# 192 keys, constants made on the chip, and indirect loads that skip rows, in a two-layer diffusion step on eight cores

## The chip, the cores and the metric

The kernel runs as one program on the 8 cores of one Trainium2 chip. Each core has a matmul engine (PE), a vector engine (DVE), an activation engine (ACT), a GpSimd engine (POOL) and a sync engine (SP, here only an issuer of transfers), and 16 DMA engines that all queues of the core share. Nothing is exchanged between the cores. The metric is device time in microseconds of the slowest core. Cores 0 to 3 are one die, cores 4 to 7 the other.

## The reference

One inference step, two layers, on two groups of tokens that don't meet: a context of 128 tokens and a latent grid of 4 rows by 64 columns. All is float32, the width is 1024.

```python
def _layer(x, mods, params, attend):
    h = _rmsnorm(x, g1) * (1 + sc1) + sh1
    a_in, a_b, a_c, p_in, q, k, v = jnp.split(h @ w_in_l, IN_SPLITS, axis=-1)
    y_attn, ctx_kv = attend(q, k, v)
    y = jnp.concatenate([_short_conv(a_in, a_b, a_c, conv_l),
                         _multi_pool(p_in, pool_w_l, pool_s_l), y_attn], axis=-1)
    x = x + gt1 * (y @ w_out_l)
    h = _rmsnorm(x, g2) * (1 + sc2) + sh2
    x = x + gt2 * _peer(h, wq_l, sk_l, u_l, v_l)
```

The six modulation vectors per layer come from a linear map of SiLU(c). Attention has 8 heads of 64. In the context group every token attends to the context. In the latent group a token attends to the 16 columns around its own in all 4 rows, with a learned bias, and to 128 cached keys and values. `_peer` picks, for each token and each of 8 heads, 16 of 16,384 experts by two rounds of top-k, gathers a row u and a row v of each, and adds gelu(u.x) times gate times v. The outputs are both groups' tokens after a final norm, and the context's keys and values of both layers.

## The kernel before, in words

**Split.** Cores 0 and 4 hold the context, each half of its tokens at the end; the other six hold a range of grid columns in all 4 rows (cores 2, 3, 6, 7: 13 columns, cores 1 and 5: 6). In layer 0 each core computes a wider set of 128 own rows (its columns and a halo of 8 to the left and 7 to the right; rows beyond that are not needed), so that layer 1 finds its neighbours on the core; in layer 1 it has 64 own rows. Keys and values are computed on each core for 256 tokens in layer 0 (two blocks of 128, `NBK`) and 128 in layer 1, and 128 cached ones come after them (`KEYS` 384 and 256). On a context core the cached columns are masked by a large negative number.

**Transfers.** The weights are 92 tiles of 1 MB, in one order written out by `stream` (L108), that SP loads into a ring of 8 (`wring`, L354 to L364). SP issues a tile when the one that held its place has been used, and the first tile of layer 1's input projection also waits here:

```python
            if tile == ("in", 1, 0):
                sp.wait_ge(u_dot.sem, rnd(0, ROUNDS[0] - 2))
```

ACT issues the condition row, the vectors, the input `xs` and a block of constants `cst` (L756 to L759). POOL issues the cached keys and values, the pooling weights and the bias after six of the eight first modulation tiles have been used (L378 to L385), fills the cached columns of the bias (L394), stores the context's keys and values by indirect DMAs whose row numbers lie out of bounds on every core but core 0 (L449, L453), and gathers the experts (L476).

**Constants.** `cst` has 1,814 columns of 128 floats: the identity, seven one-hot selections (which input row each halo segment, own row or routed row takes), masks and reciprocal counts, and a few single columns.

**Layer.** DVE multiplies the modulation tiles with SiLU(c) (`modulate`, L940). ACT and DVE norm the input, PE transposes it (L520) and selects the segments (L522), DVE and ACT evacuate with the modulation (L794, L1083). PE projects keys, queries and values (L547, L576), then per head the scores (L594, L595), one eighth of the remaining projections, the transposed probabilities and the output; DVE adds the bias and takes the maximum (L1106), where it waits for the bias. Convolution and pooling run on POOL. After the output projection (L645), the norm and the transposes come the query projections (L676), the routing on DVE, and the rounds: 128 in layer 0 and 64 in layer 1. In a round POOL gathers one expert's u and v, 8 KB a row, for up to 128 rows into one of 8 slots (rows whose index is out of bounds are skipped), DVE takes the dot product (L1202), ACT applies gelu and the gate and makes a scaled selection (L899 to L905), PE adds the values (L718), and that frees the slot. The last modulation tiles of a layer are loaded and used during its rounds.

## Time and profile before

| | |
|---|---|
| runs | 845.78, 847.20, 850.45 us, median 847.2 |
| profiled execution, its own time | 844.63 us |
| its span, slowest core (0) | 842.8 us |
| PE, DVE, ACT, POOL busy on core 0 | 73%, 60%, 33%, 36% |
| core 0 moves | 306.39 MB, mean 364 GB/s |
| weights (queue q1) / all of POOL's transfers (q0), core 0 | 96.61 MB / 207.11 MB |
| core 3 moves | 276.00 MB, mean 328 GB/s |
| core 1 moves | 217.31 MB, mean 270 GB/s |

The span is that of one execution, from the first to the last instruction of a core; the time of an execution is that of the whole program. A DMA share is the mean busy share of the core's 16 DMA engines, a rate what they moved. In slices the span is cut into 40 equal parts, 21 us each.

### The profile page before, as it was taken

To read this page: it belongs to the slowest core of one execution; us is meant where nothing else is said; L and a number is where in the kernel's file an instruction comes from. 1 tells how busy PE (TensorE), PEld (TensorE's weight loads), DVE (VectorE), ACT (ScalarE), POOL (GpSimd) and SP (SyncE) were. 2 spreads that over 40 slices of the span, in tenths; PEclk is the share of its full clock that TensorE was granted. 3 is DMA by queue.
4 is the path that set the end of the run, shared out by engine and by line. 5 is a ranking of instruction groups with operands and counts; after the bars stand their busy time and mean duration, and the time that the engine had idled before them with its cause. 6 is when DMAs were issued, how large, how long until landed. Compare 5 with 4: busy or idle time off the path is not lost.

```text
span 842.8 us, 7662 instructions; the slowest of 8 cores (804.9 to 842.8 us)
## 1 busy us (share of the span) xinstructions
PE 618.5 (73%) x2278; PEld 318.2 (38%) x2278; DVE 502.7 (60%) x1202; ACT 280.9 (33%) x799; POOL 306.9 (36%) x272
## 2 busy tenths in 40 slices
PE   1489988676778887877777776678787766766675
PEld 0368877553224332422222222257675420101120
DVE  3733682835565776666766744462465587667844
ACT  1221231323234343434343433241122343434343
POOL 4100093132343444344544444020094344444530
PEclk9999999878899999999999999989787986576686
DMA  8999999999999999999999999899999899999994
GB/s 258 335 330 336 335 330 343 332 344 374 370 371 371 392 383 385 384 387 381 397 368 399 387 395 358 308 320 368 322 315 412 330 422 420 420 421 422 421 421 174
DMA packets 43035, 306.39 MB, mean 364 GB/s; under 512 B 4977, under 2 KB 5105, under 8 KB 6258
## 3 DMA queue, kind: packets, MB, share of 16 engines
q0 software_dynamic: 29152, 207.11, 63.5%
q1 hardware_dynamic: 13328, 96.61, 33.2%
q10 hardware_dynamic: 514, 2.19, 0.8%
q8 instruction: 18, 0.29, 0.1%
q14 instruction: 23, 0.19, 0.1%
HBM read 304.57 MB, written 1.31 MB: 363 GB/s over the span
## 4 chain that ended last, share of the span: by engine, by line
DMA 50%; PE 26%; DVE 10%; issue 5%; ACT 5%; POOL 3%; SPq 0%; POOLq 0%; DVEq 0%; PEldq 0%
DMA gring<-in_uv_dram,idx 23%; DMA gring_mix<-in_uv_dram,idx 21%; PE ps L547 7%; PE ps L718 7%; DMA wring<-in_ada_t_dram 4%; DVE wring L943 3%; PE ps L645 2%; DMA wring<-in_in_t_dram 2%; PE ps L676 2%; PE ps L576 2%; DVE gring_mix L1202 1%; DVE gring L1202 1%; ACT diag L905 1%; POOL gring L476 1%; PE ps L497 1%
## 5 line engine op out<-in xcount | busy, mean ns | idle before, releaser
L718 PE MATMUL ps<-gring,diag 128*128 128x512 f32 (+1 forms) x480 | 227.2, 721 | 93.0 <-ACT diag L905 92.9
L1202 DVE CUSTOM_DVE_ANT_0 gring<-gring,h 128x1024 f32<-128x1024 f32 x120 | 147.4, 1229 | 133.8 <-DMA gring<-in_uv_dram,idx 133.2
L476 POOL DMA_INDIRECT gring<-in_uv_dram,idx x120 | 141.5, 1179 | 202.4 <-PE ps L718 158.8
L718 PE MATMUL ps<-gring_mix,diag 128*128 128x512 f32 (+1 forms) x288 | 132.5, 721 | 47.2 <-ACT diag L905 46.7
L718 PEld LDWEIGHTS ps<-gring,diag 128*128 128x128 f32 (+1 forms) x480 | 67.9, 189 | 248.0 <-ACT diag L905 199.8
L943 DVE CUSTOM_DVE_ANT_0 wring<-wring,c_b 128x1024 f32<-128x1024 f32 x96 | 116.8, 1245 | 52.8 <-DMA wring<-in_ada_t_dram 52.5
L899 ACT ACTIVATE act_h<-hid 128x1 f32<-128x1 f32 x192 | 38.9, 203 | 298.6 <-DVE hid L1202 298.3
L476 POOL DMA_INDIRECT gring_mix<-in_uv_dram,idx x72 | 87.0, 1209 | 105.5 <-PE ps L718 94.2
L1202 DVE CUSTOM_DVE_ANT_0 gring_mix<-gring_mix,h 128x1024 f32<-128x1024 f32 x72 | 88.7, 1233 | 60.9 <-DMA gring_mix<-in_uv_dram,idx 60.3
L718 PEld LDWEIGHTS ps<-gring_mix,diag 128*128 128x128 f32 (+1 forms) x288 | 40.0, 187 | 133.9 <-ACT diag L905 105.4
L547 PE MATMUL ps<-hT,wring 128*128 128x128 f32 (+4 forms) x512 | 78.1, 310 | 6.2 <-DMA wring<-in_in_t_dram 3.7
L547 PEld LDWEIGHTS ps<-hT,wring 128*128 128x128 f32 x512 | 71.2, 200 | 12.7 <-issue 5.0
L905 ACT ACTIVATE diag<-cst,wgt 128x128 f32<-128x128 f32 (+1 forms) x192 | 73.6, 383 | 6.3
L901 ACT ACTIVATE wgt<-act_h,gates 128x1 f32<-128x1 f32 x192 | 56.5, 294 | 6.2
L676 PE MATMUL ps<-wring,h2T 128*128 128x256 f32 (+1 forms) x256 | 49.4, 423 | 1.1 <-ACT h2T L849 1.1
L405 POOL TENSOR_SCALAR yT<-br,vec 128x128 f32<-128x128 f32 (+1 forms) x4 | 5.0, 1248 | 117.9 <-DVE br L1128 117.9
L676 PEld LDWEIGHTS ps<-wring,h2T 128*128 128x128 f32 (+1 forms) x256 | 36.8, 184 | 12.6 <-issue 4.6
L520 PE MATMUL ps<-cst,xn 128*128 128x128 f32 x24 | 6.8, 340 | 24.4 <-ACT xn L787 24.4
L576 PE MATMUL ps<-wring,hT 128*128 128x256 f32 x96 | 21.7, 383 | 2.5 <-DMA wring<-in_in_t_dram 1.8
L645 PE MATMUL ps<-wring,yT 128*128 128x256 f32 (+1 forms) x128 | 22.4, 396 | 0.5 <-PE ps L645 0.5
L816 ACT ACTIVATE pr<-pr,stat 128x384 f32<-128x384 f32 (+1 forms) x16 | 9.0, 562 | 37.1 <-DVE stat L1110 37.1
L576 PEld LDWEIGHTS ps<-wring,hT 128*128 128x128 f32 x96 | 17.9, 190 | 5.8 <-DMA wring<-in_in_t_dram 2.4
(170 smaller groups left out, 568.1 us busy)
## 6 DMA issues: line engine op xcount, KB each, us to landing
wring<-in_ada_t_dram SPq DMA_DIRECT2D x48, 1024.0 KB, 20.7
wring<-in_in_t_dram SPq DMA_DIRECT2D x20, 1024.0 KB, 15.8
wring<-in_q_t_dram SPq DMA_DIRECT2D x16, 1024.0 KB, 13.0
wring<-in_out_t_dram SPq DMA_DIRECT2D x8, 1024.0 KB
sk<-in_sk_t_dram POOLq DMA_DIRECT2D x2, 1024.0 KB, 16.4
gring<-in_uv_dram,idx POOLq DMA_INDIRECT x120, 15.9
gring_mix<-in_uv_dram,idx POOLq DMA_INDIRECT x72, 15.8
xs<-in_x_n_dram ACTq DMA_DIRECT2D x1, 1024.0 KB, 17.5
```

Of the source, the lines that this page charges most:

```text
L476: pool.indirect_dma_start(slot(R)[0:NROW[l]], None, uv, bass.IndirectOffsetOnAxis(ap=idx[0:NROW[l], r:r + 1], axis=0), bounds_check=DEPTH ...
L547: last = mm(out[:, 0:n], w[:, k, half * P:(half + 1) * P], columns(k), start=k == 0, stop=k == KC - 1)
L576: last = mm(out[:, 0:TCOLS], hT[:, k, b * P:(b + 1) * P], w[:, k], start=k == 0, stop=k == KC - 1)
L645: last = mm(mixed(l, i), yT[:, k, 0:n_own], w_i[:, k], start=k == 0, stop=k == KC - 1)
L676: last = mm(ps[rows_of(c), 4 + g % 2, 0:2 * P], h2T[:, k, 0:n_own], w[c][:, k], start=k == 0, stop=k == KC - 1)
L718: last = mm(sums(l, half), diag[0:n_row, R % DIAGS, 0:n_own], slot(R)[0:n_row, D + half * 512:D + (half + 1) * 512], start=r == 0, stop=r ...
L816: A(pr[0:n_own, n % 2, 0:KEYS[l]], pr[0:n_own, n % 2, 0:KEYS[l]], ACT.Exp, bias=stat[0:n_own, 8 + n % 2:9 + n % 2], accum_out=stat[0:n_own ...
L899: A(act_h[0:n_row, r:r + 1], hid[0:n_row, r:r + 1], ACT.Gelu_apprx_tanh).then_inc(gelu_rdy.sem, 1)
L901: A(wgt[0:n_row, r:r + 1], act_h[0:n_row, r:r + 1], ACT.Copy, scale=gates[0:n_row, r:r + 1]).then_inc(wgt_rdy.sem, 1)
L905: A(diag[0:n_row, R % DIAGS, 0:n_own], spread[0:n_row, 0:n_own], ACT.Copy, scale=wgt[0:n_row, r:r + 1]) \
L943: V.tensor_tensor_reduce(w, w, c_b[:], 1.0, 0.0, ALU.mult, ALU.add, mods[:, l, 2 * j + c:2 * j + c + 1]).then_inc(ada_used.sem, 1)
L1202: V.tensor_tensor_reduce(slot(R)[0:n_row, 0:D], slot(R)[0:n_row, 0:D], h2[0:n_row], 1.0, 0.0, ALU.mult, ALU.add, hid[0:n_row, r:r + 1]).th ...
```

## The change

Layer 0 takes 192 keys (a block of 128 and one of 64, `IN_BLOCK`) in place of 256: on a latent core `core_tokens` lists the tokens that the own rows can see. The 956 one-hot columns and 700 columns of masks and counts leave the constants: ACT loads two rows (`marks_n`), PE spreads them over 128 partitions into four PSUM banks, DVE compares the one-hot part with the partition number, ACT copies the rest. The bias of layer 0 comes head by head by eight indirect DMAs that fetch only the needed rows of the core (112 of 128 on cores 3 and 6, 104 on core 2, none on the context cores), and the cached keys and values of both layers by indirect DMAs that fetch all rows on latent cores and none on context cores; POOL fills the tiles first. Core 0 stores the keys and values of layer 0, core 4 those of layer 1. The first input tile of layer 1 waits for the value matmuls of 124 rounds. Loops over blocks and matmuls on `xn`, `vN` and `prT` follow the new block sizes.

```diff
+IN_BLOCK = ((P, 64), (P,))
+NKEY = tuple(sum(b) for b in IN_BLOCK)
...
-NCONST = 0
-for _name, _n in (("ident", P), ("pair", NCT[1]), ("sel0", NBK[0] * NSEG[0]),
-                  ("sel1", NSEG[1]), ("own1", NCT[1]), ("rows0", NCT[0]), ("back0", NCT[0]), ("rows1", NCT[1]), ("mask0", NSEG[0]), ("mask1", NSEG[1]), ("rcnt0", 2 * NCT[0]), ("rcnt1", 2 * NCT[1]),
-                  ("iota", TOPK), ("eps", 1), ("cached", 1), ("skip0", 1), ("skip1", 1), ("store", 5 * DEPTH)):
+ROWS_BIAS, ROWS_CACHE, ROWS_STORE = 0, NH, NH + DEPTH
+NROWS = ROWS_STORE + 5 * DEPTH
+SKIPPED = 1 << 20
+CONSTS, ONES, SAME = {}, {}, {}
+NCONST = NONES = NSAME = 0
+for _name, _n in (("ident", P), ("iota", TOPK), ("eps", 1), ("cached", 1), ("skip0", 1), ("skip1", 1),
+                  ("number", 1), ("in_half", 1)):
     CONSTS[_name] = (NCONST, _n)
     NCONST += _n
+for _name, _n in (("sel0", NBK[0] * NSEG[0]), ("sel1", NSEG[1]), ("own1", NCT[1]), ("rows0", NCT[0]), ("back0", NCT[0]),
+                  ("rows1", NCT[1]), ("pair", NCT[1])):
+    ONES[_name] = (NONES, _n)
+    NONES += _n
+for _name, _n in (("mask0", NSEG[0]), ("mask1", NSEG[1]), ("rcnt0", 2 * NCT[0]), ("rcnt1", 2 * NCT[1])):
+    SAME[_name] = (NSAME, _n)
+    NSAME += _n
+NMARKS = NONES + NSAME + P
...
             if tile == ("in", 1, 0):
-                sp.wait_ge(u_dot.sem, rnd(0, ROUNDS[0] - 2))
+                sp.wait_ge(v_mm.sem, rnd(0, ROUNDS[0] - 4))
...
         chain = Chain(pool, pool_ch)
+        def picked(tile, table, column, sem):
+            pool.indirect_dma_start(tile, None, table, bass.IndirectOffsetOnAxis(ap=rows[0:tile.shape[0], column:column + 1], axis=0),
+                                    bounds_check=table.shape[0] - 1, oob_is_err=False).then_inc(sem, 16)
         for l in range(DEPTH):
             if l:
                 pool.wait_ge(v_mm.sem, rnd(1, 0))
             else:
                 pool.wait_ge(ada_used.sem, 2 * len(ADA_NORM1) - 4)
-            pool.dma_start(ckT[:].rearrange("p c m -> p (c m)"), ck_t[l]).then_inc(mix_ld.sem, 16)
-            pool.dma_start(cv[:], cv_n[l]).then_inc(mix_ld.sem, 16)
             pool.dma_start(pool_blk[:], pool_t[l]).then_inc(mix_ld.sem, 16)
-            pool.dma_start(bias[0:NCT[l], :, 0:NKEY[l]], bias_n[l, 0:NCT[l], :, 0:NKEY[l]]).then_inc(bias_ld.sem, 16)
-            if l:
+            if l == 0:
+                pool.wait_ge(cst_ld.sem, 16)
+                pool.wait_ge(same_made.sem, 1)
+                pool.wait_ge(vec_ld.sem, 16)
+                pool.wait_ge(rows_ld.sem, 16)
+            G.memset(ckT[:], 0.0).then_inc(mix_clr.sem, 1)
+            G.memset(cv[:], 0.0).then_inc(mix_clr.sem, 1)
+            pool.wait_ge(mix_clr.sem, mix_clr.at(l, 2))
+            picked(ckT[:].rearrange("p c m -> p (c m)"), ck_t.rearrange("l p n -> (l p) n"), ROWS_CACHE + l, mix_ld.sem)
+            picked(cv[:], cv_n.rearrange("l p n -> (l p) n"), ROWS_CACHE + l, mix_ld.sem)
+            masked = bias[0:NCT[l], :, P:KEYS[l]]
+            last = G.tensor_scalar(masked, ident[0:NCT[l], 0:1].unsqueeze(1).to_broadcast([NCT[l], NH, KEYS[l] - P]),
+                                   0.0, const("cached")[0:NCT[l]], ALU.mult, ALU.add)
+            last.then_inc(cached_rdy.sem, 1)
+            if l == 0:
+                G.memset(bias[:, :, 0:P], 0.0).then_inc(mix_clr.sem, 2)
+                pool.wait_ge(mix_clr.sem, mix_clr.at(l, 4))
+                pool.wait_ge(cached_rdy.sem, cached_rdy.at(l, 1))
+                for h in range(NH):
+                    picked(bias[:, h, 0:NKEY[0]], bias_n, ROWS_BIAS + h, bias_ld.sem)
+            else:
+                pool.dma_start(bias[0:NCT[1], :, 0:NKEY[1]], bias1_n).then_inc(bias_ld.sem, 16)
                 pool.wait_ge(sc_mm.sem, sc_mm.at(0, GROUPS[0]))
                 pool.dma_start(sk[:].rearrange("p h k -> p (h k)"), sk_t[l]).then_inc(sk_ld.sem, 16)
...
-            if l == 0:
-                chain.then(G.tensor_copy(store[:], const("store")))
             for c in range(4):
                 pool.indirect_dma_start(k_t.rearrange("l c p m -> (l c p) m"),
-                                        bass.IndirectOffsetOnAxis(ap=store[:, 5 * l + c:5 * l + c + 1], axis=0),
+                                        bass.IndirectOffsetOnAxis(ap=rows[:, ROWS_STORE + 5 * l + c:ROWS_STORE + 5 * l + c + 1], axis=0),
                                         kT[:, c, 0:TCTX], None, bounds_check=DEPTH * 4 * P - 1, oob_is_err=False) \
                     .then_inc(kv_st.sem, 16)
             pool.indirect_dma_start(v_n.rearrange("l m c -> (l m) c"),
...
+        pe.wait_ge(marks_ld.sem, 16)
+        row = xn[0:2].rearrange("p b n -> p (b n)")
+        lower_upper = row[:, NONES + NSAME:NMARKS]
+        for bank, first, n in ((2, 0, NONES), (4, NONES, NSAME)):
+            for m in range(0, n, 512):
+                w = min(512, n - m)
+                last = mm(ps[:, bank + m // 512, 0:w], lower_upper, row[:, first + m:first + m + w], start=True, stop=True)
+        last.then_inc(marks_mm.sem, 1)
         pe.wait_ge(silu_rdy.sem, 1)
         pe.wait_ge(cst_ld.sem, 16)
+        pe.wait_ge(ones_made.sem, 2)
+        pe.wait_ge(same_made.sem, 1)
         pj = [0]
...
                 bank = ps[:, ht_bank(l, k)]
-                for b in range(NBK[l]):
-                    turn(bank[:, b * P:(b + 1) * P], xn[:, b, k * P:(k + 1) * P], ident)
-                for b in range(NBK[l]):
-                    last = mm(bank[:, n_key:n_key + n_seg], xn[:, b, k * P:(k + 1) * P], sel[:, b],
+                for b, n in enumerate(IN_BLOCK[l]):
+                    turn(bank[:, b * P:b * P + n], xn[0:n, b, k * P:(k + 1) * P], ident[0:n, 0:n])
+                for b, n in enumerate(IN_BLOCK[l]):
+                    last = mm(bank[:, n_key:n_key + n_seg], xn[0:n, b, k * P:(k + 1) * P], sel[0:n, b],
                               start=b == 0, stop=b == NBK[l] - 1)
                 last.then_inc(ht_mm.sem, 1)
...
                         pe.wait_ge(xc_evac.sem, xc_evac.at(l, 1))
-                    values = [vN[:, b, cols] for b in range(NBK[l])] + [cv[:, cols]]
+                    values = [vN[0:n_in, b, cols] for b, n_in in enumerate(IN_BLOCK[l])] + [cv[:, cols]]
                     for b, value in enumerate(values):
-                        last = mm(ps[part_, m % 2, 0:n_own], value, prT[:, m % 2, b, 0:n_own],
+                        last = mm(ps[part_, m % 2, 0:n_own], value, prT[0:value.shape[0], m % 2, b, 0:n_own],
                                   start=b == 0, stop=b == len(values) - 1)
                     last.then_inc(o_mm.sem, 1)
...
         act.dma_start(h2[0:1], c_row).then_inc(c_ld.sem, 16)
+        act.dma_start(rows[:], rows_n).then_inc(rows_ld.sem, 16)
+        act.dma_start(xn[0:2].rearrange("p b n -> p (b n)")[:, 0:NMARKS], marks_n).then_inc(marks_ld.sem, 16)
         act.dma_start(vec[:], vecs).then_inc(vec_ld.sem, 16)
-        act.dma_start(xs[:], x_n).then_inc(x_ld.sem, 16)
+        act.dma_start(xs[:, 0], x_n[0:P]).then_inc(x_ld.sem, 16)
+        act.dma_start(xs[0:IN_BLOCK[0][1], 1], x_n[P:NKEY[0]]).then_inc(x_ld.sem, 16)
         act.dma_start(cst[:], consts).then_inc(cst_ld.sem, 16)
         act.wait_ge(c_mm.sem, 1)
         A(c_b[:], ps[:, 0:2].rearrange("p a n -> p (a n)"), ACT.Silu).then_inc(silu_rdy.sem, 1)
+        act.wait_ge(marks_mm.sem, 1)
+        nc.scalar.copy(same_cst[:], ps[:, 4:6].rearrange("p a n -> p (a n)")[:, 0:NSAME]).then_inc(same_made.sem, 1)
         act.wait_ge(cst_ld.sem, 16)
         act.wait_ge(vec_ld.sem, 16)
...
+        V.memset(stat[:, 0:2], 1.0)
         V.memset(hid[0:1, 0:P], 1.0).then_inc(ones_rdy.sem, 1)
         dve.wait_ge(silu_rdy.sem, 1)
         for j in ADA_NORM1[:BEFORE_X]:
             modulate(0, j, 0)
             modulate(0, j, 1)
+        dve.wait_ge(cst_ld.sem, 16)
+        dve.wait_ge(marks_mm.sem, 1)
+        alone = ONES["pair"][0]
+        spread = ps[:, 2:4].rearrange("p a n -> p (a n)")
+        V.tensor_scalar(ones_cst[:, 0:alone], spread[:, 0:alone], const("number"), None, ALU.is_equal).then_inc(ones_made.sem, 1)
+        V.tensor_scalar(ones_cst[:, alone:NONES], spread[:, alone:NONES], const("in_half"), None, ALU.is_equal) \
+            .then_inc(ones_made.sem, 1)
         pj = [0]
         for l in range(DEPTH):
             n_own, n_row, n_key, n_seg = NCT[l], NROW[l], NKEY[l], NSEG[l]
             if l == 0:
-                dve.wait_ge(x_ld.sem, 16)
-            for b in range(NBK[l]):
-                last = mean_square(xs[:, b], xn[:, b], stat[:, b:b + 1])
...
         length, (first, width) = TLAT, COLUMNS[core]
-        source = list(range(length))
         start0 = [GRID * s + first - HALO_L for s in range(4)]
         needed0 = [width + HALO_L + HALO_R] * 4
         start1, needed1 = [GRID * s + first for s in range(4)], [width] * 4
+        seen = set()
+        for s in range(4):
+            for t in range(max(0, start0[s]), min(length, start0[s] + needed0[s])):
+                seen |= set(range(max(0, t - HALO_L), min(length, t + HALO_R + 1)))
+                left = min(max(t % GRID - NCOLS // 2, 0), GRID - NCOLS)
+                seen |= {GRID * row + left + i for row in range(ROWS) for i in range(NCOLS)}
+        source = sorted(seen) + [-1] * (NKEY[0] - len(seen))
     inside = lambda t: t if 0 <= t < length else -1
     plan = {"length": length, "source": source}
...
-        out[:, CONSTS["store"][0] + 5 * l:CONSTS["store"][0] + 5 * l + 5] = np.arange(P)[:, None] + np.array(first)
     put("eps", np.full((P, 1), EPS))
     put("cached", np.full((P, 1), NEG if core in CTX_AT else 0.0))
     put("iota", np.tile(np.arange(TOPK), (P, 1)))
+    rows[:, NONES + NSAME:] = np.repeat(np.eye(2), P // 2, axis=1)
+    return out, rows
+def row_numbers(core):
+    plan = core_tokens(core)
+    out = np.full((P, NROWS), SKIPPED, np.uint32)
+    p = np.arange(P)
+    if core not in CTX_AT:
+        wanted = np.array(plan["need0"])
+        for h in range(NH):
+            out[wanted, ROWS_BIAS + h] = (h * P + p)[wanted]
+        for l in range(DEPTH):
+            out[:, ROWS_CACHE + l] = l * P + p
+    for l in range(DEPTH):
+        if core == CTX_AT[l]:
+            for c in range(4):
+                out[:, ROWS_STORE + 5 * l + c] = P * (4 * l + c) + p
+            out[:, ROWS_STORE + 5 * l + 4] = P * l + p
     return out
```

## Rows read from the trace of the kernel before

**Rows 1.** Spans of the cores: first to last instruction, mean granted TensorE clock.

```profile
...
core 0: 842.8 us, clock 0.893
...
core 2: 827.5 us, clock 0.894
core 3: 841.9 us, clock 0.889
core 4: 840.4 us, clock 0.898
...
core 6: 840.5 us, clock 0.892
```

**Rows 2.** The page, core 0, forty slices: DMA share in tenths, rate.

```profile
...
DMA  8999999999999999999999999899999899999994
GB/s 258 335 330 336 335 330 343 332 344 374 370 371 371 392 383 385 384 387 381 397 368 399 387 395 358 308 320 368 322 315 412 330 422 420 420 421 422 421 421 174
```

**Rows 3.** The DMA view, core 1, rate in forty slices.

```profile
...
GB/s 271 335 333 333 338 335 323 326 335 290 292 277 294 277 278 277 277 276 278 277 277 279 275 277 276 295 338 352 281 337 358 232 160 158 159 159 159 158 159 70
```

**Rows 4.** The DMA view, core 2, rate in forty slices.

```profile
...
GB/s 269 339 331 337 333 335 330 335 338 333 337 325 332 322 324 327 326 330 325 323 330 326 334 324 334 273 350 329 341 336 334 331 333 339 324 342 328 336 328 113
```

**Rows 5.** The DMA view, core 3, share in tenths and rate.

```profile
...
DMA  8999999999999999999999999899999999999993
GB/s 259 334 332 334 332 334 331 336 339 332 333 337 341 341 341 325 344 329 345 335 344 337 340 340 355 293 316 350 343 330 324 345 335 332 322 337 332 331 320 154
```

**Rows 6.** The DMA view, core 0, issues: queue, count, KB each, median us to landing.

```profile
...
bias<-in_bias_n_dram POOLq DMA_DIRECT2D x1, 1024.0 KB, 20.3
cst<-in_consts_dram ACTq DMA_DIRECT2D x1, 907.0 KB, 23.2
```

**Rows 7.** The chain of waits, core 0, layer 0: start, length, what.

```profile
...
56.64 7.16 PE ps L547 x32
...
88.29 2.81 PE ps L547 x16
```

**Rows 8.** Timeline of core 0, start: start, length, engine, line, operation.

```profile
...
36.95 1.40 POOL L394 TENSOR_SCALAR bias<-cst 128x1024 f32<-128x1024 f32 x1
...
37.53 1.90 DVE L943 CUSTOM_DVE_ANT_0 wring<-wring,c_b 128x1024 f32<-128x1024 f32 x1 [0.15 <-DMA wring<-in_ada_t_dram]
...
41.10 2.57 ACT L794 ACTIVATE hT<-ps,mods,gs 128x448 f32<-128x448 f32 x4 [11.20 <-DVE gs L954]
```

**Rows 9.** Timeline of POOL, core 0, layer 0.

```profile
...
0.75 8.63 POOL L374 MEMSET gring<- 128x10240 f32 x1 [0.29 <-POOLq L1424]
34.08 0.71 POOL L382 DMA_DIRECT2D ckT<-in_ck_t_dram  x1 [24.70 <-DVE mods L943]
...
127.80 1.09 POOL L449 DMA_INDIRECT out_k_t_dram<-kT,store  x1 [0.93 <-POOL store L447]
129.19 2.06 POOL L449 DMA_INDIRECT out_k_t_dram<-kT,store  x1 [0.30 <-issue]
```

**Rows 10.** Timeline of core 0, first scores of layer 0.

```profile
...
88.46 0.56 DVE L1106 CUSTOM_DVE_ANT_0 pr<-ps,bias 128x384 f32<-128x384 f32 x1 [8.14 <-PE ps L595]
```

**Rows 11.** Windows of core 3, end of layer 0: engines busy, PEclk, DMA share, rate.

```profile
...
535.00:539.00 4.00, 2.34 (x6) 0.84 (x5) 2.01 (x3) 0.90 (x3) 0.00 (x0) 1.00 0.46 127
```

**Rows 12.** Windows of core 0: end of layer 0, late mixer of layer 1.

```profile
...
541.00:547.00 6.00, 3.97 (x8) 1.35 (x8) 2.47 (x4) 1.88 (x8) 0.00 (x0) 1.00 0.65 224
...
610.00:670.00 60.00, 47.98 (x344) 35.90 (x344) 35.88 (x108) 16.89 (x44) 33.07 (x35) 0.83 0.91 342
```

**Rows 13.** Timeline of core 3, end of layer 0: value matmuls and first weight load.

```profile
...
532.11 1.99 PE L718 MATMUL ps<-gring,diag 128*128 128x512 f32 x4 [0.20 <-ACT diag L905]
...
537.35 0.33 SPq L364 DMA_DIRECT2D wring<-in_in_t_dram  x1
```

**Rows 14.** Windows of core 4, around its skipped stores of layer 0.

```profile
...
112.00:127.00 15.00, 12.78 (x89) 10.68 (x89) 13.22 (x32) 5.34 (x15) 13.38 (x19) 0.95 1.00 323
127.00:142.00 15.00, 14.85 (x77) 12.88 (x75) 3.76 (x6) 3.75 (x7) 5.12 (x5) 0.94 1.00 336
```

More of the change, by code:

```diff
@@ L179, in build @@
     stat = at("stat", [P, 32])
-    store = at("store", [P, 5 * DEPTH], U32)
+    rows = at("rows", [P, NROWS], U32)
     xs = at("xs", [P, NBK[0], D])
@@ L1309, in core_constants @@
     out = np.zeros((P, NCONST), np.float32)
+    rows = np.full((2, NMARKS), -1, np.float32)
     def put(name, a):
-        first, n = CONSTS[name]
-        out[:a.shape[0], first:first + n] = a.reshape(a.shape[0], n)
+        a = a.reshape(a.shape[0], -1)
+        if name in CONSTS:
+            first, n = CONSTS[name]
+            out[:a.shape[0], first:first + n] = a
+        elif name in ONES:
+            first, n = ONES[name]
+            rows[:, first:first + n] = np.where(a.any(axis=0), a.argmax(axis=0), -1)
+        else:
+            first, n = SAME[name]
+            rows[:, NONES + first:NONES + first + n] = a[[0, P // 2]]
     put("ident", np.eye(P))
@@ L1336, in core_constants @@
         put(f"skip{l}", np.where(needed, l * EXPERTS, 2 * DEPTH * EXPERTS)[:, None])
-    for l in range(DEPTH):
-        first = [P * (4 * l + c) for c in range(4)] + [P * l] if core == CTX_AT[0] else [8 * DEPTH * P] * 5
-        out[:, CONSTS["store"][0] + 5 * l:CONSTS["store"][0] + 5 * l + 5] = np.arange(P)[:, None] + np.array(first)
     put("eps", np.full((P, 1), EPS))
@@ L1394, in core_layout @@
     context = core in CTX_AT
+    constants, rows = core_constants(core)
+    bias = bias_layout(core, rpb)
     x = x_prompt[0] if context else x_sample[0]
```

91 lines of the change are left out of this document (51 added, 40 removed).

## The prediction

> **What bounds the kernel now.** I read the spans of the cores first. Core 0 ends last (842.8 us), but cores 3, 4 and 6 end within 2.4 us of it [rows 1]: whatever is gained must be gained on all four. Cores 0 and 4 hold the context, cores 3 and 6 latent columns, and the change treats the two kinds differently.
>
> Next the slices. On cores 0 and 3 the share of the DMA engines is 9 (90% or more) in nearly every slice from the second to the last but one [rows 2, 5], while PE is busy 73% of the span and DVE 60%. So this is a kernel whose transfers hardly ever stop: its length is bytes by rate plus the moments at which the engines run dry. The rate is the next thing to see. Core 0 gets 330 to 340 GB/s in the mixer of layer 0, some 385 in the rounds of that layer and 421 in those of layer 1; its neighbour core 1, slice by slice, gets 335, 277 and 159 [rows 2, 3]. From slice 2 to slice 25 the two add up to about 664 (330 + 333 in slice 3, 383 + 278 in slice 15). Cores 2 and 3, both saturated to the end, get some 330 each, again about 664 [rows 4, 5]. I read that as one ceiling for two neighbours, and 421 as what a core reaches whose neighbour leaves room. "HBM Reference" of the Trainium skill, under Specifications, says that the two cores of a domain share about 716 GB/s; the trace shows 664 for the pair. By the page's figure the bytes below would be worth 4.1 us in place of 4.4, an estimate that the sum does not use.
>
> The last slice is not on this budget: its DMA share is 3 or 4, it is compute after the last gather, and the change leaves it alone.
>
> **The change part by part, on core 3** (the sum for core 6 is the same).
>
> 1. Bytes that leave layer 0. The constants were 1,814 columns, 907 KB as the issue says [rows 6]; now 150 columns (77 KB), two rows of marks (2 x 1,784 floats, 14 KB) and the row numbers (10 KB): 0.83 MB less. The input is 64 rows of 4 KB shorter: 0.26 MB. The bias was 1,024 KB [rows 6]; core 3 needs 4 x 28 = 112 of 128 rows, 8 heads of 768 B each, 0.69 MB: 0.36 MB less. Cached keys and values, stores and the bias of layer 1 stay the same there. Sum 1.45 MB; at 333 GB/s [rows 5] 4.4 us. Its neighbour core 2 loses as much (104 rows), so the common ceiling does not eat it. Since the DMA engines don't idle between 10 us and the end of layer 0's rounds, these 4.4 us come off the end, provided that the compute chain moves up by as much, or the queue would run dry. It does: the eighth modulation tile, which ends the first wait, lands 3.3 us earlier (1.09 MB ahead of it); two of the key projections of 7.16 us [rows 7] go from 256 to 192 columns, where one of 192 takes 2 x 2.81 us [rows 7], so 3.1 us. That is 6.4 us of room for 4.4; smaller score matmuls and evacuations come on top, unpriced.
>
> 2. On the context cores the same step is larger: bias (1.05 MB) and cached keys and values (2 x 0.26 MB) vanish, 2.66 MB, 8.0 us (6.4 if the chain's room is all there is), and 0.52 MB again in layer 1, 1.6 us. In layer 1 core 0 also loses its stores and core 4 gets them, 0.52 MB in a stretch where the DMA share of a context core is 0.91 [rows 12], so I cost it at nothing (up to +1.6 us on core 4). With step 3 core 0 goes to 842.8 - 8.0 - 1.6 - 1.5 = 832, core 4 to 829, 1.6 us more by the smaller room: they are no longer last.
>
> 3. The earlier release of layer 1's weights. SP waits now for the dot product of round 126 of 128: on core 3 the first of these loads is issued at 537.35 us [rows 13], and from 535 to 539 the engines are only 46% busy [rows 11], on core 0 65% from 541 to 547 [rows 12]: about 2.1 us lost on each. The new wait is for the value matmuls of the 124th round, which on core 3 start at 532.11 and take 1.99 us [rows 13], so 534.1: 3.2 us earlier, into the gap. Bounds: up to +2.1 us gained if the gap closes; against it, the new loads share engines with the last four gathers, and these could be late by the full 3.2 us on a path that runs through the norm; that is a loss only if the transfers stop being what layer 1 waits for. The neighbour uses part of any gap (421 against 333 above), so closing it is worth less than its length. I take 1.5 us, nearest to the gap's own row.
>
> 4. What is added at the start. DVE makes the one-hot columns: 956 columns out of PSUM, two instructions; the nearest row, hT, moves 448 columns in about 0.64 us (2.57 us for four [rows 8]), so 1.4 us. ACT copies 700 columns, 1 us. Four matmuls of 512 columns on PE. All fall ahead of the norm, while DVE waits for tiles; the path there is the eighth tile. Cost 0; without that cover 1.4 us, which the chain's spare room of 2.0 us (6.4 less 4.4) still holds.
>
> 5. What is added on POOL, layer 0. It wakes after the sixth tile, at 34.08 us [rows 9], then at about 31. Memsets of 512, 512 and 1,024 elements (8.63 us for 10,240 [rows 9]: 1.7 us), a masked fill of 1,536 elements (1.40 us for 1,024 [rows 8]: 2.1 us), and ten indirect DMAs, which POOL issues 1.3 us apart [rows 9]: 13 us. So the last is issued at about 49 us, and with the 20.3 us that the bias takes to land today [rows 6] it is there at 69. DVE needs it at 88.46, less 7 us, and it now waits 8.14 us for the scores there [rows 10]: cover of 12 us. If every issue took 2.06 us, as one does [rows 9], 8 us of the cover go and nothing is late. Behind these issues on POOL stands only the convolution, whose projection comes after the first scores, and on DVE the attention. The fill runs beside DVE: the modulation that overlapped today's fill took 1.90 us [rows 8], and with a longer fill a second one may be stretched as much, by 0.7 us or so, inside the same room. In layer 1 two indirect DMAs and two memsets, about 4 us more of POOL right after layer 0's end, with the norm and all key and query projections still ahead of their use: nothing.
>
> 6. The cost of an indirect row that is skipped. Core 4 already skips all rows of five stores in layer 0, between 127 and 134 us: 336 GB/s from 127 to 142 against 323 in the 15 us before, DMA share 1.00 in both [rows 14]. So 640 skipped rows cost no bytes that can be seen. For rows of 768 B no row exists; the bounds are nothing and the POOL spacing of 1.28 us each (below, as the rival).
>
> Sum: core 3 841.9 - 4.4 - 1.5 = 836.0, core 6 834.6, core 0 about 832. The span goes from 842.8 to 836.0, the profiled execution from 844.63 to 837.8. The median of the runs is 847.2, 2.6 us above that execution; less the same 6.8 us that is 840.4 us.
>
> **The rivals.**
>
> A. Most of it is given back: no gain from the gap, because the last gathers are late by what the loads gain, and part of the bytes only lets core 2 run sooner. For it: cores 2 and 3 share their ceiling, and core 2 ends 14 us earlier anyway [rows 1]. Against it: core 2 saves as many bytes in the same stretch. About 2.5 us instead of 6.8: 844.7, no change to be measured.
>
> B. The small indirect transfers cost a saturated queue more than their bytes. The place is 34 to 60 us of layer 0, and ten of them, two more in layer 1, replace three loads and two. If the engines got nothing else done for 1.28 us of each [rows 9], that is 12 x 1.28 = 15.4 us, less 5.9: 847.2 + 9.5 = 857, slower. It decides from 0.5 us each (12 x 0.5 = 6). Against it: the five stores of core 4 leave no dent in its rate [rows 14]. "DMA: Bandwidth & Descriptors" of the Trainium skill, under Rules for kernel authors, wants many small transfers coalesced into a large one, as under 64 KB one pays mostly overhead, and under Anatomy of one DMA gives some 2 us as the fixed part of each; taken as time of the engines, twelve would be 24 us, an estimate that goes into no sum here. The trace agrees with it in neither of the two windows of core 4.
>
> C. The compute chain of layer 0 is the bound and the full DMA share only follows it. For it: in the chain of waits the projections follow one another, with no wait for a weight between them [rows 7]. Then all 6.4 us of the chain come off on every core, and with 2.1 of the gap core 0 ends at 834.3, core 3 at 833.4: 847.2 - 8.5 = 838.7. Against it: a queue that follows would show holes in its share, and there are none [rows 2, 5].
>
> **How the numbers follow.** A measurement of this kernel can tell about 0.5% from no change: 843.0 to 851.4 is "same". The forecast, 840.4, gets 0.64; A 0.23; B 0.05; C 0.08. The forecast is 2.6 us under the border, so about 0.05 of it falls into "same", as does all of A but 0.03: faster 0.70, same 0.25, slower 0.05. The range goes down to C, less the 1.4 us by which the lowest run stands under the median and some 2 us for what is unpriced in the chain (835), and up through A with as much for the runs (847); B lies outside.
>
> **What would show it.** Right: core 3 or 6 last, at 834 to 838, and cores 0 and 4 well below them; rates of about 664 for a pair as before; the eighth tile some 3 us earlier; core 3's gathers about 4 to 6 us earlier; no hole at 0.46 at the end of layer 0's rounds. Wrong: a dent in the rate between 34 and 60 us (B), DVE waiting for the bias at the first scores, holes in the DMA share during the mixer of layer 0 on core 3 (then the chain's room was overrated), or core 0 last again.

## The result and the profile after

The changed kernel takes 860.8 us (median of 4 runs, 859.6 to 864.3), the kernel before 847.5 us in the same session: a ratio of 1.016, 95% interval 1.0125 to 1.0192. It is 1.6% slower; the forecast was 840.4 us, with a range of 835 to 847.

The spans answer [rows 1]; the columns are the same.

```profile
core 0: 855.6 us, clock 0.912
...
core 3: 856.2 us, clock 0.898
...
core 6: 857.7 us, clock 0.887
```

The saturated cores all end 13 to 17 us later, so the cause is common to both kinds of core. The DMA view of core 3 answers [rows 5]: share in tenths, then GB/s in forty slices of 21.4 us, then its totals.

```profile
DMA  8994999999999999999999999999999999999993
GB/s 254 340 298 148 323 312 327 335 318 337 330 328 344 325 333 333 345 331 338 331 347 331 337 348 323 352 328 341 332 330 344 328 333 335 327 330 326 331 335 138
DMA packets 43376, 274.56 MB, mean 321 GB/s; under 512 B 9123, under 2 KB 9491, under 8 KB 10310
```

The bytes did go: 274.56 MB where the same line of the kernel before has 276.00, so 1.44 MB less, where step 1 counted 1.45. But slice four, 64 to 86 us, now shows share 4 and 148 GB/s. The ring of 8 tiles was full and nobody took tiles out: SP issues no weights from 43.3 us to 73.0 us, when the key projections (L597) are through with the first tile. The chain of waits of core 3 says why; start, length, what.

```profile
4.11 23.65 DMA cst<-in_consts_dram
...
29.13 1.13 DVE xn L1017
...
36.14 0.75 PE ps L570 x2
36.88 1.87 PE ps L572 x4
...
57.63 7.53 PE ps L583 x32
65.16 7.76 PE ps L597 x32
...
73.21 5.45 PE ps L597 x32
```

Two things are new. DVE waits for the constants until 27.8 us ahead of the mean square. And the transposes (L570) and selections (L572) take 2.57 us for each of eight chunks, from 36.1 to 56.8 us. Grouped by line and shape between 26 and 66 us, the kernel before has on core 3 (busy us, mean ns of one):

```profile
L547 PE MATMUL ps<-hT,wring 128*128 128x256 f32 x64 | 14.3, 382 | 0.3 <-PE ps L547 0.3
L522 PE MATMUL ps<-cst,xn 128*128 128x192 f32 x32 | 7.9, 377 | 0.0
L533 PE MATMUL ps<-xs,cst 128*32 128x512 f32 x32 | 5.3, 829 | 4.2 <-DVE hT L1083 4.2
```

and the changed kernel:

```profile
L572 PE MATMUL ps<-ones_cst,xn 128*128 128x192 f32 x16 | 8.1, 607 | 0.0
L572 PE MATMUL ps<-ones_cst,xn 64*128 64x192 f32 x16 | 8.0, 605 | 0.0
L583 PE MATMUL ps<-xs,ones_cst 128*32 128x512 f32 x16 | 3.9, 1059 | 0.9 <-DVE hT L1149 0.9
L583 PE MATMUL ps<-xs,ones_cst 64*32 64x512 f32 x16 | 3.9, 1058 | 0.0
```

A selection of the same 128 rows and 192 columns went from 377 to 607 ns on average, and the own-token products (L583) stand at 1,059 ns, where 594 is their faster value (below). So TensorE ran at the lower of its two levels (1.2 GHz in place of 2.4, as the 32 own-token products take 7.5 us where e1, below, takes 3.6) through these 28 us of products and into the first key projections (7.8 us, where the next 32 take 5.4), although it was busy throughout. The granted-clock column doesn't show it: it says 1.00. Windows of core 3: PE, weight loads, DVE, ACT and POOL busy, granted clock, DMA share, GB/s.

```profile
50.00:60.00 10.00, 9.14 (x28) 3.82 (x31) 3.87 (x7) 0.67 (x1) 7.87 (x7) 1.00 0.98 328
60.00:75.00 15.00, 14.70 (x67) 9.74 (x60) 4.36 (x8) 3.13 (x5) 0.00 (x0) 1.00 0.14 55
```

A share of 0.14 over 15 us is 12.9 us without transfers. The first key projection starts at 65.1 us where the kernel before has 49.3. The first gather of layer 0 then starts 14.1 us late on this core (183.25 us for 169.19), and the span is 14.3 us longer: that is all of this core's loss.

### The profile page after: what moved, and what is told of

Its sections match the earlier page's. It is cut to its first block, busy times and chain, and to the rows that moved or that the text cites. A ratio compares the mean times of both kernels' runs of the same rounds, so it can differ in the third digit from the quotient of the medians.

```text
span 857.7 us, 7712 instructions; the slowest of 8 cores (814.4 to 857.7 us)
## 1 busy us (share of the span) xinstructions
PE 641.3 (75%) x2286; PEld 317.9 (37%) x2286; DVE 500.1 (58%) x1205; ACT 281.1 (33%) x800; POOL 312.5 (36%) x283
## 2 busy tenths in 40 slices
DMA packets 43376, 274.56 MB, mean 320 GB/s; under 512 B 9123, under 2 KB 9491, under 8 KB 10310
## 4 chain that ended last, share of the span: by engine, by line
DMA 49%; PE 27%; DVE 8%; issue 7%; ACT 4%; POOL 4%; SPq 0%; ACTq 0%; POOLq 0%; DVEq 0%; PEldq 0%
DMA gring<-in_uv_dram,idx 34%; DMA gring_mix<-in_uv_dram,idx 8%; PE ps L597 6%; PE ps L769 6%; DMA wring<-in_in_t_dram 3%; PE ps L626 3%; DMA cst<-in_consts_dram 3%; DVE gring L1268 3%; PE ps L727 2%; PE ps L696 2%; DVE wring L1001 2%; POOL gring L515 2%; PE ps L572 2%; ACT diag L963 1%; PE ps L547 1%
## 5 line engine op out<-in xcount | busy, mean ns | idle before, releaser
L769 PE MATMUL ps<-gring,diag 128*128 128x512 f32 (+1 forms) x480 | 229.9, 738 | 95.9 <-ACT diag L963 95.7
L515 POOL DMA_INDIRECT gring<-in_uv_dram,idx x120 | 138.9, 1158 | 214.4 <-PE ps L769 170.9
L1001 DVE CUSTOM_DVE_ANT_0 wring<-wring,c_b 128x1024 f32<-128x1024 f32 x96 | 115.8, 1238 | 38.2 <-DMA wring<-in_ada_t_dram 31.8
L515 POOL DMA_INDIRECT gring_mix<-in_uv_dram,idx x72 | 79.9, 1109 | 113.4 <-PE ps L769 102.9
L597 PE MATMUL ps<-hT,wring 128*128 128x192 f32 (+3 forms) x512 | 77.1, 310 | 4.3 <-DMA wring<-in_in_t_dram 2.1
L963 ACT ACTIVATE diag<-ones_cst,wgt 128x128 f32<-128x128 f32 (+1 forms) x192 | 73.6, 383 | 6.3
L597 PEld LDWEIGHTS ps<-hT,wring 128*128 128x128 f32 x512 | 72.1, 205 | 9.6 <-issue 5.6
L626 PE MATMUL ps<-wring,hT 128*128 128x256 f32 (+1 forms) x96 | 24.6, 416 | 1.2 <-PE ps L626 0.6
L1172 DVE CUSTOM_DVE_ANT_0 pr<-ps,bias 128x320 f32<-128x320 f32 (+1 forms) x16 | 7.2, 449 | 29.2 <-PE ps L645 29.0
L570 PE MATMUL ps<-cst,xn 128*128 128x128 f32 (+1 forms) x24 | 8.4, 372 | 18.2 <-ACT xn L843 18.2
L626 PEld LDWEIGHTS ps<-wring,hT 128*128 128x128 f32 (+1 forms) x96 | 18.0, 192 | 7.4 <-issue 3.0
```

Of the source, the lines that this page charges most:

```text
L515: pool.indirect_dma_start(slot(R)[0:NROW[l]], None, uv, bass.IndirectOffsetOnAxis(ap=idx[0:NROW[l], r:r + 1], axis=0), bounds_check=DEPTH ...
L597: last = mm(out[:, 0:n], w[:, k, half * P:(half + 1) * P], columns(k), start=k == 0, stop=k == KC - 1)
L626: last = mm(out[0:n, 0:TCOLS], hT[:, k, b * P:b * P + n], w[:, k], start=k == 0, stop=k == KC - 1)
L769: last = mm(sums(l, half), diag[0:n_row, R % DIAGS, 0:n_own], slot(R)[0:n_row, D + half * 512:D + (half + 1) * 512], start=r == 0, stop=r ...
L963: A(diag[0:n_row, R % DIAGS, 0:n_own], spread[0:n_row, 0:n_own], ACT.Copy, scale=wgt[0:n_row, r:r + 1]) \
L1001: V.tensor_tensor_reduce(w, w, c_b[:], 1.0, 0.0, ALU.mult, ALU.add, mods[:, l, 2 * j + c:2 * j + c + 1]).then_inc(ada_used.sem, 1)
```

## The experiments

Theory T: the second input block has only 64 rows now; the stream of products with it at the start leaves TensorE at its lower level, the chain of layer 0 is late, and the transfers stop for want of free tiles (the hole). Rivals: Q, the constants come late on ScalarE's queue; K, 192 keys lose in themselves; B, the small indirect transfers (rival B of the prediction). Ratios are to the kernel before, with 95% intervals; the runs of one group share a chip.

**First group: e1 to e4.** The changed kernel itself did not run in this group, and the kernel before takes 844.9 us in the median of the runs behind the ratios, as most of them hold a pair of long cores (last part of this section). Its four runs without such a pair take 834.3 to 838.4 us: beside these e1 is no gain, and e2 and e4 are 1.6% slower, as h0 is below. The expected times built on the 860.8 us of the result, and all four were missed; here the durations and the hole decide.

e1, both input blocks with 128 rows, so 256 keys:

```diff
-IN_BLOCK = ((P, 64), (P,))
+IN_BLOCK = ((P, P), (P,))
```

> The changed kernel with two full blocks of 128 rows in layer 0 again (256 keys; the second block is filled with zero rows), all else as changed. Theory T: the transposes and selections of layer 0 run at half rate from 36 to 57 us because half of them work on blocks of 64 rows. Then here the selection of a k (x4) falls from 1.94 us to 0.82 after the first two or three k, the first key projection starts at about 50 us instead of 65, the hole in the DMA share is under 3 us instead of 12, and the time, with 0.6 MB more to load and 3 us more of projections, is 850 to 854. Rival R (the low rate comes from PE's long idle stretch or from the small matmuls of the marks before it): the selections stay at 1.9 us, and the time is 861 to 866.

e1: 836.9 us, ratio 0.992 (0.988 to 0.996). By line and shape, core 3, 26 to 66 us:

```profile
L572 PE MATMUL ps<-ones_cst,xn 128*128 128x192 f32 x32 | 8.0, 380 | 0.0
...
L583 PE MATMUL ps<-xs,ones_cst 128*32 128x512 f32 x32 | 3.6, 594 | 1.1 <-DVE hT L1149 1.1
```

The selections are back at 380 ns, the own-token products at 594, and core 3 moves 331 GB/s from 60 to 75 us. The constants land as late as before (28.2 us), so Q alone isn't the loss. It doesn't separate T from K, as the keys changed too.

e2, the constants second on ScalarE's queue; e3, twenty more products of the identity with itself on TensorE ahead of the transposes; e4, both:

```diff
 act.dma_start(h2[0:1], c_row)
+act.dma_start(cst[:], consts)          # e2, e4; taken out further down
```

```diff
 pe.wait_ge(cst_ld.sem, 16)
+for _ in range(20):                    # e3, e4
+    mm(ps[:, 6, 0:P], ident, ident, start=True, stop=True)
 pe.wait_ge(ones_made.sem, 2)
```

> The changed kernel with the constants issued second on ACT's queue, right behind the condition row, ahead of row numbers, marks, vectors and input. Theory T: DVE's wait of 9 us for the constants ahead of the one-hot columns goes, the norm and the transposes start 5 to 6 us earlier (30 us instead of 36), still at half rate: 854 to 856. Rival (the input, not the constants, is what lands late): DVE waits for the input instead, no change, 860 to 861.

> The changed kernel with 20 extra matmuls of 128 rows by 128 columns (identity by identity, result unused) on PE between the landing of the constants and the transposes. Theory T in its first form (blocks of 64 rows keep the rate low whatever came before): the extra ones raise the rate, and the transposes fall back to 1.9 us per selection after a few k: 857 to 861. Rival (PE came to them from a long stretch of little work, and full-size matmuls ahead of them are enough): selections at 0.82 us throughout, transposes end at about 45 us instead of 57, 849 to 852.

> Constants first and the 20 extra matmuls together. If both parts are what was lost (6 us of waiting, 11 us of half rate), the first key projection starts at about 46 to 48 us as in the kernel before, no hole in the DMA share, and what the change saves in bytes shows: 840 to 846. If the half rate stays in spite of the extra matmuls: 854 to 856.

e2: 849.1 us, 1.0085 (1.0033 to 1.0138). Now the input lands last, at 28.1 us, the first transpose comes at 35.3 in place of 36.1, still at the lower level, and the hole stays. e4: 849.4 us, 1.0077 (1.0022 to 1.0133), the same: its extra products end at 28 us, 7 us ahead of the transposes, which are slow again. e3: 845.7 us, 1.0039 (0.9993 to 1.0084), and it splits by core within one execution. On core 3 the extra products end at 34.8 us and the stream starts fast but falls; timeline of PE:

```profile
36.34 0.50 PE L572 MATMUL ps<-cst,xn 128*128 128x128 f32 x2 [1.53 <-ACT xn L845]
36.77 1.11 PE L574 MATMUL ps<-ones_cst,xn 128*128 128x192 f32 x4
...
40.14 1.94 PE L574 MATMUL ps<-ones_cst,xn 128*128 128x192 f32 x4
```

On core 6 the gap ahead of it is 0.87 us for 1.53, and it stays fast to the end (still 1.11 us at 44.2). The spans follow, first and last instruction, mean granted clock:

```profile
core 3: 843.5 us, clock 0.891
...
core 6: 830.6 us, clock 0.877
```

So the same program is 13 us longer on a core whose stream fell than on one where it didn't (in g1, below, these two end at 830.9 and 832.1 us). The other cores agree: the gap is 1.43 to 1.96 us on the six whose stream fell, 0.73 and 0.87 us on cores 7 and 6. DMA shares from 60 to 75 us: 0.27 on core 3, 1.00 on core 6.

**Second group: g1 to g4.** g1 keeps 192 keys and gives TensorE full rows: the idle half of the second block is zeroed and takes part in the transposes, selections and own-token products. The transposes of that block become plain products with the identity in place of `turn`, the kernel's transpose.

```diff
+ROWS_IN = ((P, P), (P,))
-turn(bank[:, b * P:b * P + n], xn[0:n, b, k * P:(k + 1) * P], ident[0:n, 0:n])
+mm(bank[:, b * P:b * P + n], xn[:, b, k * P:(k + 1) * P], ident[:, 0:n], start=True, stop=True)   # n = 64
-for b, n in enumerate(IN_BLOCK[l]):    # selections, own tokens, norm
+for b, n in enumerate(ROWS_IN[l]):
+V.memset(xs[IN_BLOCK[0][1]:P, 1], 0.0)
```

> 192 keys as in the changed kernel, but TensorE gets the second block of the input as 128 rows (64 of them zero) in the transposes, selections and own-token products; scores, projections and values stay at 192 keys. Theory T (64-row blocks keep TensorE at its half rate, and that is the loss): selections fall from about 600 ns to 330 to 380 ns, the key projections of 192 columns run at the full rate, core 3's DMA share between 60 and 75 us is 0.95 or more, and since 0.26 MB of input and 0.23 MB of bias are gone against the 256-key version (836.9 us), 0.49 MB / 333 GB/s = 1.5 us, the time is 834 to 838 us. Rival K (not the rows but 192 keys themselves lose the time, by fewer columns on TensorE or in attention): the half rate and the hole stay, 850 to 860 us.

834.0 us, 0.9962 (0.9902 to 1.0023). Core 3, by line and shape, and the window of the hole:

```profile
L601 PE MATMUL ps<-hT,wring 128*128 128x192 f32 x64 | 10.9, 329 | 0.3 <-PE ps L601 0.3
L576 PE MATMUL ps<-ones_cst,xn 128*128 128x192 f32 x32 | 9.1, 420 | 0.0
L587 PE MATMUL ps<-xs,ones_cst 128*32 128x512 f32 x32 | 3.6, 594 | 0.9 <-DVE hT L1153 0.9
```

```profile
60.00:75.00 15.00, 14.03 (x97) 12.67 (x97) 5.65 (x10) 1.87 (x7) 0.00 (x0) 1.00 1.01 334
```

K falls: the keys are 192 and nothing is lost. With more arithmetic (on zeros) the time is 2% below that of the changed kernel, by the two ratios. Beside the kernel before it is no gain that can be told.

g2 is g1 with the old wait for layer 1's first weights, g3 is g1 with another order at the start, g4 is g1 with direct loads of bias and cached keys.

```diff
-sp.wait_ge(v_mm.sem, rnd(0, ROUNDS[0] - 4))
+sp.wait_ge(u_dot.sem, rnd(0, ROUNDS[0] - 2))                        # g2
```

```diff
 # g3: ScalarE's queue: marks, input, constants, then vec, rows
-dve.wait_ge(cst_ld.sem, 16)      # ahead of the mean squares, with the two one-hot instructions
 dve.wait_ge(marks_mm.sem, 1)
 ...
 inverse_root(l, 0, NBK[l], P)
+dve.wait_ge(cst_ld.sem, 16)      # and the one-hot instructions here
```

```diff
-picked(ckT, ..., ROWS_CACHE + l, ...)   # g4; likewise cv, and the bias of layer 0 (8 heads)
+pool.dma_start(ckT[:].rearrange("p c m -> p (c m)"), ck_t[l])
```

> The run with full 128-row blocks, with the first weights of layer 1 released again by the old wait. If the new wait is worth what step 3 of the prediction gave it (1.5 us), this run is 1.5 us slower than the one with full rows; what the two traces show (rounds of layer 0 longer, mixer of layer 1 shorter by as much) says 0 with 1 us to either side; if the early transfers cost more in the last gathers than they give back, it is 1 to 3 us faster.

> The run with full rows, with another order at the start: ScalarE's queue loads marks, input, constants and then vectors and row numbers, and VectorE sums the squares before it waits for the constants and makes its one-hot tables after the reciprocal. Theory Q (the landing goes by the packets ahead on that queue: 256 of 128-row loads leave from ahead of the constants): constants land at 20 to 24 us in place of 28, the first hT on core 3 is written 3 to 4 us earlier. If core 3 is then still bound by its transfers without a hole, the time moves by under 1 us; if the chain at the start sets the time, it falls by 3 to 4 us. Rival (the landing goes by bytes or by the other queue's order alone): constants land at 26 us or later and nothing moves.

> The run with full rows, with the bias of layer 0 and the cached keys and values loaded by direct DMAs again and the fills on GpSimd as before. If the indirect loads only save bytes: cores 0 and 4 move 0.79 + 0.52 MB more in layer 0 and 0.52 MB in layer 1, 1.31 MB / 333 GB/s = 3.9 us and 1.3 us, so their spans grow by 4 to 5 us; core 3 moves 0.1 MB more, 0.3 us; the time is 1 to 4 us longer than with full rows. Rival B (each small indirect transfer costs the full queue more than its bytes): cores 1, 2, 3, 5, 6 and 7 end 3 us or more earlier than with full rows.

g2: 833.0 us, 0.9946 (0.9888 to 1.0003), no difference from g1 that can be told. In the one trace of each, its rounds of layer 0 are shorter: on core 3, first gather to the start of layer 1's loads by POOL, 166.5 to 532.1 us against 168.7 to 541.9 in g1, 7.6 us less. Layer 1 gives most of it back: from its first gather to the end of the span it is 186.9 us (641.2 to 828.1) against 180.3 (650.6 to 830.9). Moved earlier on a full queue, these loads only changed places with others.

g3: 831.0 us, 0.994 (0.9879 to 1.0001). The issues of ScalarE's queue on core 3 (KB, us from issue to landing), in the changed kernel

```profile
xs<-in_x_n_dram ACTq DMA_DIRECT2D x1, 512.0 KB, 19.0
xs<-in_x_n_dram ACTq DMA_DIRECT2D x1, 256.0 KB, 21.3
...
cst<-in_consts_dram ACTq DMA_DIRECT2D x1, 75.0 KB, 23.7
```

and in g3

```profile
xs<-in_x_n_dram ACTq DMA_DIRECT2D x1, 512.0 KB, 11.9
xs<-in_x_n_dram ACTq DMA_DIRECT2D x1, 256.0 KB, 14.6
...
cst<-in_consts_dram ACTq DMA_DIRECT2D x1, 75.0 KB, 17.0
```

82 KB behind the constants in place of ahead of them bring them 6.7 us earlier, while cutting them from 907 KB [rows 6] to 75 had brought nothing, with 66 rows more ahead of them (130 of row numbers and marks, 64 fewer of input). So beside a full queue landing goes here more by the rows that stand ahead (256 of them moved) than by bytes; no run changes the bytes alone. "DMA: Bandwidth & Descriptors" of the Trainium skill, under Queues, rings and completion order, says that an engine turns from queue to queue packet by packet; these rows fit that. The first hT on core 3 comes at 38.8 us for 43.2.

g4: 833.9 us, 0.9964 (0.9911 to 1.0018): as g1, on every core within its spread. Rival B is out, and so is the expected gain: with 1.8 MB more, cores 0 and 4 end at 828.0 and 827.5 us where g1 has 828.2 and 825.6 (medians, runs with a long pair of cores left out), in place of 4 to 5 us later.

**Third group: h0 to h3.** h0 is the changed kernel again. h1 is g1 with the transposes (and `turn`), h2 with the selections, back at 64 rows; h3 is g1 with the edits of g2 and g3 together.

```diff
-for b, n in enumerate(ROWS_IN[l]):      # h2: selections only
+for b, n in enumerate(IN_BLOCK[l]):
     last = mm(bank[:, n_key:n_key + n_seg], xn[0:n, b, ...], sel[0:n, b], ...)
```

> The changed kernel once more, beside the others of this call. Theory T: the loss is its own and not one of the chip or the hour: 1.0% to 2.2% over the kernel before, the hole in core 3's DMA between 62 and 75 us again. Rival (the 860.8 us was a bad hour): within 0.8%.

> The run with full rows, but the transposes take 64 rows again; the selections and own-token products keep 128 (64 of them zero). If any 64-row product in the stream keeps TensorE at its half rate: half rate through the projections, hole, time as the changed kernel (1.0% to 2.2% over before). If the rate goes by how much of the array the whole stream uses (the 64-row transposes are 2.9 of 18.7 us of PE's work there on core 3): the rate rises a little later than with full rows, by 45 us, no hole, time within 0.4% of the run with full rows.

> The run with full rows, but the selections take 64 rows of the second block again (8.0 of 18.7 us of PE's work there on core 3 in the changed kernel); transposes and own-token products keep 128. If any 64-row product keeps the half rate, or if the selections alone are enough: half rate until the own-token products at least, hole, 1.0% to 2.2% over before. If the rate goes by the use of the whole stream, it rises late (after 48 us) or on some cores only, time between the run with full rows and the changed kernel.

> Full rows, the new order at the start and the old wait for the first weights of layer 1 together. On the chip of the last call the order was worth 3.0 us and the old wait 1.0 us beside the run with full rows, both within the spread. If they add up and the chain at the start is what the time follows: 0.6% to 1.2% faster than before. If the transfers set the end and the order moved nothing that lasts: 0.2% to 0.5% faster.

h0: 848.9 us, 1.016 (1.0137 to 1.0188): the loss is the kernel's, on another chip too. h1: 836.0 us, 1.0006 (0.9984 to 1.0028); on core 3 the rate rises at 41 us. h2: 844.2 us, 1.0128 (1.0088 to 1.0168). Windows of core 3 from 60 to 75 us, of h0, h2 and h1:

```profile
60.00:75.00 15.00, 14.70 (x75) 9.78 (x68) 4.32 (x8) 3.28 (x6) 0.00 (x0) 1.00 0.17 59
```

```profile
60.00:75.00 15.00, 14.39 (x98) 13.73 (x95) 4.23 (x9) 4.05 (x8) 0.00 (x0) 1.00 0.51 184
```

```profile
60.00:75.00 15.00, 14.09 (x99) 13.12 (x98) 5.44 (x12) 1.75 (x6) 0.00 (x0) 1.00 1.00 320
```

Shares of 0.17, 0.51 and 1.00 go with +1.6%, +1.3% and 0: the loss follows the hole. That any 64-row product is enough falls with h1, and so does the kind of transpose as the reason; the selections, the larger part of the stream, carry most of it. In h2 they stay at 581 to 605 ns to their end, and the rate rises in the own-token products (813 ns on average).

h3: 830.1 us, 0.9943 (0.9923 to 0.9962), faster than both kernels. In its chain on core 3 the transfers are back in front:

```profile
4.73 28.21 DMA wring<-in_ada_t_dram
...
35.37 29.03 DMA wring<-in_in_t_dram
64.44 9.02 PE ps L630 x32
```

**The kernel before, b1 and b2.** On these chips its runs end near 835 or near 845 us, by pairs of neighbouring cores. Two traces of it:

> The kernel before, unchanged, with a trace. On these chips its runs end at 834 to 836 or at 843 to 847 us, and in the longer ones a pair of neighbouring cores ends 10 to 14 us after the other pairs (843 and 816 where others have 830 and 803). Theory: a pair is longer when TensorE of one of its cores stays at the half rate through the products at the start of layer 0, so that its DMA queue stands still as in the changed kernel; then the longer pair shows 1059 ns for the own-token products and a hole of 8 us or more in its rate, the shorter pairs 594 to 830 ns and no hole. Rival: the pairs differ somewhere else (layer 1 or the rounds), and their starts are alike.

> The kernel before, unchanged, once more: as for the first of the two; a second chance to see long and short pairs side by side in one execution.

850.1 and 848.3 us (single runs). In b2 pairs 2/3 and 4/5 are long (844.3 and 846.3 us on cores 3 and 4), the others short (829.3 on core 0). The theory as I put it falls: the own-token products take 797 ns on core 4 and 929 on core 3, not 1,059, against 827 on core 0, and neither long core has a hole from 60 to 90 us. But the place is the same, layer 0's mixer. Windows of core 0 (short):

```profile
60.00:90.00 30.00, 28.32 (x161) 24.79 (x160) 8.02 (x16) 4.02 (x12) 0.00 (x0) 1.00 1.00 340
90.00:120.00 30.00, 29.10 (x178) 24.89 (x176) 25.67 (x63) 8.68 (x24) 15.21 (x17) 1.00 1.00 336
```

and of core 4 (long):

```profile
60.00:90.00 30.00, 28.78 (x139) 24.75 (x138) 7.31 (x13) 2.97 (x9) 0.00 (x0) 0.81 0.99 336
90.00:120.00 30.00, 29.09 (x140) 24.77 (x138) 17.15 (x45) 6.34 (x17) 6.89 (x8) 0.81 0.81 259
```

The granted clock is 0.81 on core 4 through the mixer, the transfers fall to 0.81, and its first gather comes at 184.6 us for 168.6. Cores 2, 3 and 5, the rest of the long pairs, are at 0.81 from 60 to 120 us too, the four others at 1.00; in b1 core 4 (848.1 us) is at 0.81 as well, with its first gather at 187.3 us. PE is busy 28 to 29 of 30 us on both cores: at the full clock PE and the transfers take nearly the same time in layer 0's mixer, and in these traces what slows PE there shows at the end. Why a pair draws 0.81 stays open.

## Why the prediction was wrong, step by step

**Step 1** failed in its second half. The bytes went nearly as counted (1.44 MB for 1.45). "Provided that the compute chain moves up by as much ... It does", with 6.4 us of room, is the step that missed. The key projections do shrink, by 3.4 us where 3.1 were counted, but only where PE runs fast: two of them take 10.9 us in g1, 14.3 with 256 columns. The eighth tile comes 5.3 us earlier (DVE takes it up at 32.9 us on core 3 in h3, at 38.2 before, where step 1 had 3.3), but in the changed kernel DVE wasn't there to take it. What the prediction didn't price at all were the transposes, selections and own-token products on 64 rows: 9.0 us of transposes and selections became 20.7, and the own-token products went from 5.3 to 7.5. That is 14 us against the 6.4 counted the other way. With the later start of step 4 (5.3 us), less 3.4 us that PE waits less for hT, it makes the 15.8 us by which the first key projection is late. The sign that the prediction named for this, holes in the DMA share during the mixer on core 3, came. How little room there was to begin with b2 shows: at 0.81 of the clock the transfers fall with PE. And the 4.4 us are not seen even with the start mended: core 3 ends at 830.9 us in g1, and at 831.7 in the kernel before (medians, runs with a long pair left out).

**Step 2**: the bytes left, the 8.0 and 1.6 us did not. g4 puts 1.8 MB back on cores 0 and 4 and nothing moves. In the versions with full rows they are not last (g1: 828.2 and 826.9 us, cores 3 and 6 830.9 and 832.1), but on that chip core 0 wasn't in the kernel before either: 829.7 us there and 831.8 on core 4, 831.7 and 831.1 on cores 3 and 6 (medians as above).

**Step 3**: the gap is closed; core 3 of the changed kernel issues the first weights of layer 1 at 547.8 us, and the window around it has a share of 1.00 where [rows 11] had 0.46.

```profile
545.00:550.00 5.00, 3.13 (x8) 1.05 (x7) 1.50 (x3) 1.53 (x5) 0.00 (x0) 1.00 1.00 306
```

No gain of 1.5 us is seen: g2 undoes it and is no slower. From the issue of the last gather to POOL's first load of layer 1, core 3 takes 23.5 us in g1 and 18.7 in g2: that fits last gathers made late by the early weights, the loss that the step named as its other bound. The rounds of layer 1 win it back.

**Step 4**: "cost 0" was wrong. The cover named was DVE's wait for tiles; but the new instructions wait for the constants, and the mean squares and the fourth tile stand behind them. The first transpose came 5.3 us later (36.1 for 30.8). g3, which moves that wait and lets the constants land earlier, wins 4.4 us at the first hT; in the time 3.0 us, within the spread.

**Steps 5 and 6** held in what they cost. POOL's last issue in layer 0 is at 57.5 us, later than the 49 of the working; timeline of core 3, first and last bias pick, then DVE's first scores:

```profile
48.55 1.07 POOL L402 DMA_INDIRECT bias<-in_bias_n_dram,rows  x1 [0.80 <-POOL bias L428]
...
57.50 1.99 POOL L402 DMA_INDIRECT bias<-in_bias_n_dram,rows  x1 [0.27 <-issue]
```

```profile
103.50 0.49 DVE L1172 CUSTOM_DVE_ANT_0 pr<-ps,bias 128x320 f32<-128x320 f32 x1 [14.24 <-PE ps L645]
```

DVE waits there for the scores as in [rows 10], not for the bias. No dent in the rate comes with the picks on core 3 (328 GB/s from 50 to 60 us), nor, in h3, with the skipped rows of core 0, whose picks are issued from 40.5 to 51.7 us (339 GB/s from 40 to 50 us, 345 from 50 to 60).

**The rivals.** None of them held this outcome. Rival B gave the nearest time, 857 us, by a mechanism that g4 rules out: that would have been luck. Rival C came closest to the mechanism: its objection, that a queue that follows would show holes, is what the changed kernel shows. The prediction read a full DMA share as the sign that only bytes count; a share of 1.00 with PE at 29 of 30 us is two limits side by side. With the start mended, h3 gains 0.6%, 4.8 us. That is of the size of step 1's 4.4, but no proof of it: h3 also has the new order at the start and the old wait, and g1 without them shows no gain beyond its spread.

## What to carry to other kernels

Ahead of an edit that trims rows of a matmul stream, look at what else that stream does: here half-empty blocks left TensorE at its lower level for more than 28 us, and padding them with zeros was 2% faster than leaving them out. Where a queue is full and an engine is busy in the same stretch, price both; bytes saved come off only if the engine keeps up. Beside a full queue, the order of the loads on a second one moved a landing by 6.7 us here, where a cut to a twelfth of the bytes had not.

## What the hardware showed that I had not expected

- TensorE, busy 9.1 of the 10 us from 50 to 60 and without a pause through the own-token products behind them, stayed at the lower level (1,059 ns for a product that takes 594) with a granted clock of 1.00 in the rows. "TensorE: Matmul & The Clock Gate" of the Trainium skill, Part 1, has a monitor of how busy PE has been that sets full or half rate; the two levels agree with these rows, the busy time that the profile counts did not tell them apart. In these traces only the durations of equal shapes told which level it was.
- In e3 gaps of 1.43 us and more went with the fall on six cores, 0.73 and 0.87 us with none on two. The extra products took longer on those two (7.4 and 7.5 us for 6.3 to 6.8), so that the gap is the reason is only argued.
- 75 KB, with 66 rows more ahead of them, took 23.7 us to land on core 3 where 907 KB had taken 24.0.
